# A decoder block's first pass: weight casts requested at twice the rate, and the normed rows of tiles 8 to 15 turned by DMA instead of TensorE

## The edit

For tiles 8 to 15 the label `tr` becomes `turn`: SyncE issues a DMA transpose from xn straight into hTA, and TensorE's transposes and ScalarE's copies of these tiles go. In the order of those tiles all four `ya` and all four `ga` groups come between the turn and the first reader `q`. The copy of hTA to scratch is issued at `q`. The 24 casts of w_up and w_down are requested during tiles 2 to 5, six a tile, instead of during tiles 2 to 9, three a tile, and the eight casts behind them at tiles 6 to 8 instead of 10 to 13.

```diff
--- before.py
+++ after.py
@@ -122,6 +122,9 @@
     c["c_ovl"] = np.zeros((128, 33), bf)
     c["c_ovl"][0:127] = np.concatenate([np.full((127, 1), 2.0, f), ovl], axis=1).astype(bf)
     return c
+
+
+TURNED = 8
 
 
 class Prog:
@@ -323,7 +326,8 @@
 
 
         def project(t):
-            out = [("tr", t, 0), ("tr", t, 1)]
+            how = "tr" if t < TURNED else "turn"
+            out = [(how, t, 0), (how, t, 1)]
             out += [("q", t, 0), ("k", t, 0), ("q", t, 1), ("k", t, 1)]
             out += [("v", t, 0, 0), ("v", t, 0, 1), ("zt", t, 0), ("g", t, 0, 0), ("g", t, 0, 1)]
             out += [("v", t, 1, 0), ("v", t, 1, 1), ("zt", t, 1), ("g", t, 1, 0), ("g", t, 1, 1)]
@@ -358,8 +362,11 @@
                 fill += [("xn", t + 1, 1)]
 
             ya = [("ya", t - 1, cc) for cc in range(4)] if t >= 1 else []
-            fill += ya[0:1] + new[0:1] + ya[1:3] + new[1:2] + ya[3:4] + [("ga", t, 0)] + new[2:] + [("ga", t, 1)]
-            fill += [("rot", t, 0), ("ga", t, 2), ("ga", t, 3)]
+            if new and t + 1 >= TURNED:
+                fill += new[0:2] + ya + [("ga", t, cc) for cc in range(4)] + new[2:12] + [("rot", t, 0)] + new[12:]
+            else:
+                fill += ya[0:1] + new[0:1] + ya[1:3] + new[1:2] + ya[3:4] + [("ga", t, 0)] + new[2:] + [("ga", t, 1)]
+                fill += [("rot", t, 0), ("ga", t, 2), ("ga", t, 3)]
             core = []
             for c in range(2):
                 core += [("inner", t, c), ("mix", t, c), ("kv", t, c, 0), ("kv", t, c, 1), ("norm", t, c)]
@@ -392,6 +399,7 @@
         s_const, s_con2, s_one = self.sem("r_const"), self.sem("r_con2"), self.sem("r_one")
         s_x = [self.sem(f"r_x{i}") for i in range(4)]
         s_sq, s_rs, s_xn = self.sem("r_sq"), self.sem("r_rs"), self.sem("r_xn")
+        s_turn = [self.sem(f"r_turn{i}") for i in range(2)]
         s_tr, s_ta, s_td = self.sem("r_tr"), self.sem("r_ta"), self.sem("r_td")
         s_gen, s_ga, s_gd = self.sem("r_gen"), self.sem("r_ga"), self.sem("r_gd")
         s_pin, s_inT = self.sem("r_pin"), self.sem("r_inT")
@@ -419,7 +427,10 @@
                 pe.wait_ge(s_td, tr_dve[ti[lab] - 1])
 
             def h_ready(t):
-                pe.wait_ge(s_ta, tr_act[ti[("tr", t, 1)]])
+                if t < TURNED:
+                    pe.wait_ge(s_ta, tr_act[ti[("tr", t, 1)]])
+                else:
+                    pe.wait_ge(s_turn[t % 2], 32 * ((t - TURNED) // 2 + 1))
 
             pe.wait_ge(s_const, 16)
             for lab in order:
@@ -667,8 +678,10 @@
                 if kind == "xn":
                     k = 2 * t + lab[2]
                     dve.wait_ge(s_rs, k + 1)
-                    if k >= 2:
+                    if 2 <= k < 2 * TURNED + 2:
                         dve.wait_ge(s_tr, ti[("tr", (k - 2) // 2, k % 2)])
+                    elif k >= 2 * TURNED + 2:
+                        dve.wait_ge(s_turn[(t - 1) % 2], 32 * ((t - 1 - TURNED) // 2 + 1))
                     eng.scalar_tensor_tensor(out=xn[k % 2][:], in0=xt[k % 4][:], scalar=ss[k % 4][:, 0:1], in1=gmix[:], op0=ALU.mult, op1=ALU.mult).then_inc(s_xn, 1)
                 elif kind == "q":
                     hh = lab[2]
@@ -778,27 +791,27 @@
                         for i in range(2):
                             self.load(pool, 10 + i, wro[:, i, :, :].rearrange("p k n -> p (k n)"), self.w_ret_o[:, i * 4096:(i + 1) * 4096])
 
-                    if 2 <= t < 10:
-                        kc, h = t - 2, lab[2]
-                        rows = slice((2 * kc + h) * 176, (2 * kc + h + 1) * 176)
-                        self.load(pool, 12 + 3 * kc + h, us[rows, :], self.w_up[rows, :])
-                        if h == 1:
-                            rows = slice(kc * 352, (kc + 1) * 352)
-                            self.load(pool, 14 + 3 * kc, self.wdn_scr[rows, :], self.w_down[rows, :])
-
-                    if (t, lab[2]) == (10, 0):
+                    if 2 <= t < 6:
+                        kc = 2 * (t - 2) + lab[2]
+                        for h in range(2):
+                            rows = slice((2 * kc + h) * 176, (2 * kc + h + 1) * 176)
+                            self.load(pool, 12 + 3 * kc + h, us[rows, :], self.w_up[rows, :])
+                        rows = slice(kc * 352, (kc + 1) * 352)
+                        self.load(pool, 14 + 3 * kc, self.wdn_scr[rows, :], self.w_down[rows, :])
+
+                    if (t, lab[2]) == (6, 0):
                         for k in range(2):
                             self.load(pool, self.w_c + k, w2[k][:].rearrange("p n d -> p (n d)"), self.w2[k])
-                    elif (t, lab[2]) == (10, 1):
+                    elif (t, lab[2]) == (6, 1):
                         for k in range(2):
                             self.load(pool, self.w_c + 2 + k, self.w1_scr[k], self.w1[k])
-                    elif (t, lab[2]) == (11, 0):
+                    elif (t, lab[2]) == (7, 0):
                         self.load(pool, self.w_c + 4, self.wnq_scr, section("nq"))
-                    elif (t, lab[2]) == (12, 0):
+                    elif (t, lab[2]) == (7, 1):
                         self.load(pool, self.w_c + 5, self.wno_scr, self.w_nsa_o)
-                    elif (t, lab[2]) == (12, 1):
+                    elif (t, lab[2]) == (8, 0):
                         self.load(pool, self.w_c + 6, self.wgb_scr, section("gb"))
-                    elif (t, lab[2]) == (13, 0):
+                    elif (t, lab[2]) == (8, 1):
                         self.load(pool, self.w_c + 7, self.wout_scr, self.w_out)
                 elif kind == "kv" and lab[3] == 0:
                     n = 2 * t + lab[2]
@@ -842,8 +855,17 @@
                     for b2 in range(2):
                         sp.wait_ge(s_kv[b2], 48 * (NTL // 2))
                     self.load_cr(eng, 1, k)
-                if kind == "tr" and lab[2] == 1 and t >= 2:
-                    sp.wait_ge(s_ta, tr_act[ti[lab]])
+                if kind == "turn":
+                    sub = lab[2]
+                    sp.wait_ge(s_xn, 2 * t + sub + 1)
+                    sp.wait_ge(s_gen, gi[("ga", t - 2, 3)])
+                    sp.wait_ge(s_h[b], 16 * (t // 2))
+                    eng.dma_start_transpose(out=hTs[b][:, :, sub * 128:(sub + 1) * 128], in_=xn[sub][:]).then_inc(s_turn[b], 16)
+                elif (kind == "q" and t >= TURNED or kind == "tr" and 2 <= t < TURNED) and lab[2] == 1:
+                    if t < TURNED:
+                        sp.wait_ge(s_ta, tr_act[ti[lab]])
+                    else:
+                        sp.wait_ge(s_turn[b], 32 * ((t - TURNED) // 2 + 1))
                     eng.dma_start(out=self.hT_scr[:, :, ts], in_=hTs[b][:]).then_inc(s_h[b], 16)
                 elif kind == "key" and lab[2] == 1:
                     sp.wait_ge(s_ga, gen_act[gi[lab]])
```

## What the kernel has to compute

```python
h = rmsnorm(x, norm_mix[l])
proj = h @ w_in[l]
(rq, rk, rv, rg, nq, kcr, vcr, ksl, vsl, kwn, vwn, ngate,
 ga, gb) = jnp.split(proj, split_at, axis=-1)
y_a = retention(rq.reshape(B, S, RET_HEADS, RET_DK), rk.reshape(B, S, RET_HEADS, RET_DK),
                rv.reshape(B, S, RET_HEADS, RET_DV), rg, ret_gn_g[l]) @ w_ret_o[l]
y_b = nsa(nq, kcr, vcr, ksl, vsl, kwn, vwn, ngate, ...) @ w_nsa_o[l]
merged = jax.nn.sigmoid(ga) * y_a + jax.nn.sigmoid(gb) * y_b
x = x + merged @ w_out[l]
x = x + conv_ffn(rmsnorm(x, norm_ffn[l]), w_up[l], conv_w[l], conv_b[l], w_down[l])
...
return rmsnorm(x, norm_final)
```

## Baseline

| what | value |
|---|---|
| median of 3 runs | 2470.47 us (2468.52 to 2731.34) |
| the profiled execution | 2468.74 us |
| its span on the slowest core | 2467.2 us |
| busy: PE, DVE, ACT, POOL | 2375.9, 1402.9, 1324.5, 369.6 us |
| mean granted clock of TensorE, cores | 0.989 to 0.992 |
| moved by software DMA (the casts) | 37.87 MB |

### Its profile

The page is one execution under the profiler, slowest core; times in us unless marked ns, Lnnn a source line. Parts: engine busy times, 40 slices in busy tenths (PEclk is TensorE's granted clock), DMA queues, the critical chain, the costliest instruction groups (busy, mean ns, idle before and its releaser), DMA issues. The chain is left out here.

```text
span 2467.2 us, 60822 instructions; the slowest of 8 cores (2455.4 to 2467.2 us)
## 1 busy us (share of the span) xinstructions
PE 2375.9 (96%) x20992; PEld 1748.9 (71%) x20992; DVE 1402.9 (57%) x3169; ACT 1324.5 (54%) x3151; POOL 369.6 (15%) x537
## 2 busy tenths in 40 slices
PE   6999999999997799999999998999999999999998
PEld 4778777778776466766666665777777777777776
DVE  2445455455452666576666673566666666655555
ACT  3445455455452676776777774444445444444444
POOL 1112112111101222222222322000000000000000
PEclk9999999999998899999999999999999999999999
DMA  9956756638228522323223225611221111111110
GB/s 177 178 104 99 122 87 104 121 63 124 68 62 207 127 62 87 96 81 101 63 62 96 62 87 176 193 44 52 56 57 44 44 44 50 46 44 44 44 44 35
DMA packets 189851, 213.38 MB, mean 86 GB/s; under 512 B 113968, under 2 KB 159152, under 8 KB 185552
## 3 DMA queue, kind: packets, MB, share of 16 engines
q1 hardware_dynamic: 185872, 171.63, 24.7%
q0 software_dynamic: 3680, 37.87, 12.5%
HBM read 182.28 MB, written 82.35 MB: 107 GB/s over the span
## 5 line engine op out<-in xcount | busy, mean ns | idle before, releaser
L1401 ACT ACTIVATE s_pe<-psf 128x512 bf16<-128x512 f32 x824 | 439.9, 603 | 148.2 <-PE psf L1318 83.5
L1776 PE MATMUL psf<-s_wdn,s_uT 128*128 128x512 bf16 x1408 | 306.5, 379 | 0.0
L1776 PEld LDWEIGHTS psf<-s_wdn,s_uT 128*128 128x128 bf16 x1408 | 137.8, 98 | 162.7
L1798 ACT COPY psf<-s_halo 128x2 f32<-128x2 f32 x308 | 50.3, 163 | 377.1 <-PE psf L1764 374.2
L454 PE MATMUL psf<-s_AR,s_hTA 128*128 128x512 bf16 x1024 | 233.4, 379 | 0.9 <-DMA s_AR<-w_in 0.9
L1843 DVE SCALAR_TENSOR_TENSOR s_t<-psf,s_cw,s_t 128x256 f32<-128x256 f32 x352 | 169.6, 482 | 88.0 <-ACT s_t L1801 84.1
L1808 ACT ACTIVATE s_ge<-s_t,s_cb 128x256 f32<-128x256 f32 x352 | 178.9, 508 | 52.0 <-DVE s_t L1844 51.1
L1844 DVE SCALAR_TENSOR_TENSOR s_t<-psf,s_cw,s_t 128x256 f32<-128x256 f32 x352 | 170.3, 484 | 37.8 <-DVE s_t L1843 1.4
L1333 PEld LDWEIGHTS bank<-s_VS,s_pe 128*128 128x128 bf16 x2176 | 127.7, 98 | 69.0 <-issue 7.5
L454 PEld LDWEIGHTS psf<-s_AR,s_hTA 128*128 128x128 bf16 x1024 | 99.3, 98 | 105.6 <-issue 1.4
L1801 ACT ACTIVATE s_t<-psf,s_cw 128x256 f32<-128x256 f32 x352 | 169.1, 481 | 0.6
(11 more groups left out here) (234 smaller groups left out, 4663.5 us busy)
## 6 DMA issues: line engine op xcount, KB each, us to landing
s_xt<-x SPq DMA_DIRECT2D x48, 512.0 KB, 4.1
x_scr<-s_xt SPq DMA_DIRECT2D x32, 512.0 KB, 4.2
out<-s_osb SPq DMA_DIRECT2D x32, 512.0 KB, 2.7
wup_scr<-w_up POOLq DMA_DIRECT2D x16, 704.0 KB, 13.9
s_X<-x SPq DMA_DIRECT2D x16, 512.0 KB, 21.5
hT_scr<-s_hTA SPq DMA_DIRECT2D x16, 512.0 KB, 18.2
ma_scr<-s_maT SPq DMA_DIRECT2D x16, 512.0 KB, 15.3
s_maTN<-ma_scr SPq DMA_DIRECT2D x32, 256.0 KB, 4.4
```

The lines of the kernel that those rows point to most:

```text
L1401: eng.activation(out=pe_[(p - 1) % 7][:], in_=scb[(p - 1) % 3][:, :], func=AF.Exp, scale=0.125).then_inc(s_exp, 1)
L1776: ins = eng.matmul(pd[:, :], lhsT=uT[:, fc, sub * 128:(sub + 1) * 128], rhs=wdn[:, fc, half * 512:(half + 1) * 512], start=(fc == 0), stop ...
```

## Forecast, written ahead of the run

The prediction took TensorE's queue to bound the first pass: 2470.5 us, less 7.2 for transposes removed, plus 3 for waits on fuller DMA engines, gave 2466 us, range 2458 to 2487.

## Timing with the edit

Slower: a run takes 4.1% more time than it did.

The changed kernel took 2569.37 and 2571.91 us; the ratio to the kernel before is 1.041, interval 1.0365 to 1.0454. It is about 100 us slower.

The account below looks back on a forecast made before the run.

Parts of the forecast that it names:

- TensorE bounds the first pass, so only its queue counts: First pass: TensorE's matmuls stand end to end, busy all 40.00 us of two stretches; only what leaves its queue saves time.
- Sixteen groups of transposes less save 16 x 0.45 = 7.2 us: TensorE's queue, ninth tile on: two groups of eight transposes a tile over eight tiles go, 0.45 us each, saving 7.2 us.
- A DMA transpose lands in 3.1 us, eight groups of matmuls give it 14 us, so no wait: Turned tiles: two transposes one behind the other take 6.2 us, 14 us lie between request and reader; no wait expected.
- some us: Ninth tile, where the last big casts still run: perhaps one wait of some us for the DMA transposes.
- Doubled casts fill the DMA engines, and this costs 3 us: Tiles with doubled casts: engines full for some 200 us, stores slower, the single maT buffer's above all; waits counted as 3 us.
- GpSimd held in its ring of loads: Tiles with doubled casts: with the DMA engines full, GpSimd can be held in its ring; no separate size given.
- The strongest way to the other side: Full DMA engines delay maT's store, GpSimd's square roots and first DMA transposes, some 5 us in six tiles: 2493 us.

## Review

### Why the prediction was wrong

The prediction was 2466 us, range 2458 to 2487; the kernel took about 2570 us. The main cause of the slowdown is that the casts, now six within 4 us, hold SyncE's DMA queue for 34 to 40 us. In that queue stands the store of maT, the one buffer for a tile's output of the retention branch, and TensorE stops for it twice, 37.35 and 40.12 us on the slowest core (77.5 us of the 103.2 by which the span grew). With the doubled casts alone, nothing turned by DMA, the kernel took 2549 to 2552 us, with 78.8 us of that wait on the slowest core. With the casts as before and only the turning, no core waited for maT. A second, smaller part is 29.0 us of waiting for the ninth tile's transposes, which stand behind two casts of 2 MB.

The parts add up over the first pass. Its last `mix` matmul starts at 860.9 us, at 748.5 before, 112.4 us later. The waits for maT and for the transposes are 77.5 and 29.0 us, the waits for inT grew by 5.3, matmuls at a lower clock after the three stops cost 7, and 7.2 were saved: 111.6 us. Some 9 us come back after the first pass; from what is open.

Point by point:

- TensorE bounds the first pass, so only its queue counts: right. It was busy for all of each stretch before, and the loss is idle time of it, which grew by 108.1 us.
- Sixteen groups of transposes less save 16 x 0.45 = 7.2 us: the work did go, but the term is a gross one. Nothing was set against it for the new order of the fill. In it the four `ya` groups stand together, and TensorE's waits for inT (the masked scores that VectorE writes for `mix`) rose from 3.4 to 8.7 us; with the new casts in the old order they were 3.4 to 5.8 us by core. Net 2 us are left: with the casts spread out, the big ones moved and maT doubled, seven unheld cores began the last tile's last `mix` matmul at a median of 746.4 us, the cores of before at 748.1.
- A DMA transpose lands in 3.1 us, eight groups of matmuls give it 14 us, so no wait: the latency was right only for a quiet queue. The median in this pass was 4.6 us, but the longest 39.0 us, behind the gb and out casts. The prediction had named that place and called it "some us"; it was 11 to 30 us by core.
- Doubled casts fill the DMA engines, and this costs 3 us: **this is the step that failed.** The term of 3 us measured 77.5 us. It saw that the share would come near 1, and saw maT's store as the one at risk, but sized the wait from a mean share and a median landing (15.3 us) against a tile of slack. What counted was the burst. Six casts of 704 KB keep the engines busy for 40 to 43 us (worked out below). That alone fits into a tile of 45.6 us. But SyncE issues in order: the first burst made the store's issue 31 us late (maT full at 111, issued at 141.82 us), and so put it behind the second burst, which took it some 49 us to pass. The two together are 80 us where the slack is one tile.
- GpSimd held in its ring of loads, which the prediction also feared: it did not happen in the tiles of the stops; six casts were issued in 4 us. The ring of eight allows just such a burst.
- The strongest way to the other side named the right store and had it as 5 us in each of six tiles, 2493 us. It came as two stops of 37 and 40 us, and one of 29 at the transposes. Its chance and size were both too low.

The records of single DMA packets show why a burst does so much harm. In the page after, the casts' queue moved 37.87 MB in 3680 packets, SyncE's queue 175.83 MB in 202768 (packets, MB, share of the engines' span):

```profile
q1 hardware_dynamic: 202768, 175.83, 24.3%
q0 software_dynamic: 3680, 37.87, 11.8%
```

Counted in the packet records of the slowest core's trace, a cast of 704 KB is 32 packets of 22528 bytes, so six are 192, or 12 for each of 16 engines, and one takes 3.0 to 3.4 us in the mean. From the start of a burst's first such packet to the end of its last are 43.1, 40.4, 40.6 and 42.4 us in the four tiles. While a burst runs, the two queues start packets one for one: from 150 to 180 us 224 of the casts' queue and 224 of SyncE's, from 285 to 318 us 226 and 224. But SyncE's are of 512 bytes there, so it moved 0.11 MB in 30 us, beside 3.24 MB of the casts. The store of maT is 1024 packets of 512 bytes, 64 for each engine, and SyncE's whole queue got 14 for each in those 30 us. So the store lands only when the burst is over: the burst's last packet ends at 185.6 us, VectorE goes on at 190.91 us. No run here changed the packets' sizes.

The Trainium skill (DMA: Bandwidth & Descriptors, "Queues, rings and completion order") says that each engine goes round the queues that have work, one packet at a time; the trace agrees, with its 224 and 224 packets. The same page of the Trainium skill, in "Issuing engines are not separate DMA queues", says that the time a sequencer spends to start a DMA is usually small beside the DMA itself. That holds here for a quiet issue (0.52 us, and 3.6 us to landing), but not in the bursts: issues of 34 to 40 us are in the trace, and it is these that made one burst's delay into two.

### What to carry to other kernels

Look at how requests of bulk casts are bunched, not only at how many there are: requesting three of a tile's six some 34 us later, and moving two big ones away from a transpose, took 2570 us to 2485. A store of small packets is hit hardest, since it gets one small packet for each large one of the casts. Before moving work to a DMA queue, follow what stands ahead of it in that queue and which single buffer has its store in it; add up the hold-ups of consecutive issues, since an in-order issuer passes one on to the next. And where the metric is the slowest of eight cores, a delay that hits one core in eight costs as much as one that hits all: with casts spread, big casts late and two buffers for maT, seven cores spanned 2453.7 to 2462.7 us and the eighth 2485.2.

### What was not expected of the hardware

- An issue on SyncE, 0.5 us in quiet, took 34.12 to 40.12 us while GpSimd's casts were running. What limits the issue, such as how many requests may stand, is open.
- After each long stop TensorE worked at half speed for a while. Sixteen matmuls that take 1.91 us took 3.57 us after the stops that end at 191.74 and 325.64 us. The granted clock is the third number from the end of each line:

```profile
160.00:185.00 25.00, 0.00 (x0) 0.00 (x0) 0.00 (x0) 0.00 (x0) 0.00 (x0) 0.50 0.94 109
192.00:195.00 3.00, 3.00 (x16) 2.14 (x15) 1.53 (x4) 2.60 (x4) 0.00 (x0) 0.50 0.33 83
199.00:205.00 6.00, 6.00 (x58) 5.36 (x57) 2.11 (x5) 1.77 (x3) 0.00 (x0) 1.00 0.27 87
```

It was 0.50 (1.2 GHz) from 160 to 185 us, with TensorE idle, and for the first matmuls after, and 1.00 (2.4 GHz) again from 199 us on. The groups after the three stops took 2.4, 2.0 and 2.7 us longer than the same at the higher clock, 7 us in all.
- Among cores with one program, the number of stops differed: with casts alone one core waited 35.4 us for maT and another 78.8, and their spans are 2499.4 and 2549.0 us.
